# New tokens of a dilated attention layer: adding three patterns' probabilities by key on GpSimd, and turning seven tiles by transposes

### What is the reference?

```python
B_PATTERNS = ((128, 1), (512, 4), (2048, 16))

def dilated_sample(q, kc, vc, slopes):
    S = q.shape[1]
    W = kc.shape[1] - S
    outs, lses = [], []
    for gi, (w, r) in enumerate(B_PATTERNS):
        steps = jnp.arange(w // r + 1)
        idx = W + jnp.arange(S)[:, None] - r * steps[None, :]
        valid = idx >= 0
        idx = jnp.maximum(idx, 0)
        kg = kc[:, idx]
        vg = vc[:, idx]
        s = jnp.einsum('bshd,bskhd->bhsk', q[:, :, gi], kg).astype(jnp.float32) * HEAD_DIM ** -0.5
        s = s - slopes[gi][None, :, None, None] * (r * steps).astype(jnp.float32)
        s = jnp.where(valid[None, None], s, NEG)
        lse = jax.nn.logsumexp(s, axis=-1)
        p = jnp.exp(s - lse[..., None])
        outs.append(jnp.einsum('bhsk,bskhd->bshd', p.astype(vc.dtype), vg))
        lses.append(jnp.swapaxes(lse, 1, 2))
    return combine_groups(outs, lses)
```

### Which lines change?

GpSimd adds the probabilities of the three patterns, key by key, in five additions in place, after the exponential of the batch. TensorE then turns the seven tiles by one transpose each, and waits for these additions where it waited for the exponential. VectorE's and ScalarE's code stays.

```diff
+            def pattern_sums(b):
+
+                x = PSB[:, b % 2, :]
+                pool.wait_ge(S["sb_exp"], b + 1)
+                nc.gpsimd.tensor_tensor(x[:, 256:512], x[:, 256:512], x[:, R16:R16 + 256], ALU.add).then_inc(S["sb_add"], 1)
+                new = R16 + R4 + R1
+                nc.gpsimd.tensor_tensor(x[:, new:new + NEW], x[:, new:new + NEW], x[:, new + NEW:new + 2 * NEW], ALU.add).then_inc(S["sb_add"], 1)
+                pool.wait_ge(S["sb_add"], 5 * b + 1)
+                nc.gpsimd.tensor_tensor(x[:, 448:512], x[:, 448:512], x[:, R16 + R4:R16 + R4 + 64], ALU.add).then_inc(S["sb_add"], 1)
+                nc.gpsimd.tensor_tensor(x[:, 960:1024], x[:, 960:1024], x[:, R16 + R4 + 64:R16 + R4 + R1], ALU.add).then_inc(S["sb_add"], 1)
+                pool.wait_ge(S["sb_add"], 5 * b + 2)
+                nc.gpsimd.tensor_tensor(x[:, new:new + NEW], x[:, new:new + NEW], x[:, new + 2 * NEW:new + 3 * NEW], ALU.add).then_inc(S["sb_add"], 1)
             sample(0)
...
             sample(1)
+            pool.wait_ge(S["sb_stage"], 4)
+            pattern_sums(0)
+            pool.wait_ge(S["sb_add"], 5)
             for b in range(NEWB):
                 if b + 2 < NEWB:
                     sample(b + 2)
                 pool.wait_ge(S["sb_stage"], 2 * min(b + 3, NEWB))
+                if b + 1 < NEWB:
+                    pattern_sums(b + 1)
+                    pool.wait_ge(S["sb_add"], 5 * b + 10)
                 add(b // 2, b % 2)
...
             def sample_turn(b):
                 j = b % 2
-                pe.wait_ge(S["sb_exp"], b + 1)
+                pe.wait_ge(S["sb_add"], 5 * b + 5)
...
-                turned(PS[:, 5, 0:P], ((0, 0, P),))
-                turned(PS[:, 5, P:2 * P], ((0, P, P),))
-                turned(PS[:, 5, 2 * P:3 * P], ((0, 2 * P, P), (0, r4, P)))
-                turned(PS[:, 5, 3 * P:4 * P], ((0, 3 * P, P), (64, r1, 64), (0, r4 + P, P))).then_inc(S["sb_tr"], 1)
-                turned(PS[:, 6, 0:P], ((0, r4 + 2 * P, P),))
-                turned(PS[:, 6, P:2 * P], ((0, r4 + 3 * P, 64),))
-                turned(PS[:, 6, P:2 * P], ((64, r4 + 3 * P + 64, 64), (64, r1 + 64, 64)))
-                turned(PS[:, 6, 2 * P:3 * P], [(0, new + g * NEW, NEW) for g in range(NG)]).then_inc(S["sb_tr"], 1)
+                for c in range(4):
+                    ins = nc.tensor.transpose(PS[:, 5, c * P:(c + 1) * P], PSB[:, j, c * P:(c + 1) * P], IDN[:])
+                ins.then_inc(S["sb_tr"], 1)
+                for c in range(2):
+                    q = R16 + (2 + c) * P
+                    nc.tensor.transpose(PS[:, 6, c * P:(c + 1) * P], PSB[:, j, q:q + P], IDN[:])
+                new = R16 + R4 + R1
+                nc.tensor.transpose(PS[0:NEW, 6, 2 * P:3 * P], PSB[:, j, new:new + NEW], IDN[:]).then_inc(S["sb_tr"], 1)
```

More of the change, by code:

```diff
@@ L193, in program @@
             cA tsa sa_q sa_s sa_ttr sa_exp sa_es sa_p sa_tr sa_evA sa_evD sa_pv sa_out sa_outlo
-            home0 home1 home2 home3 home4 tsb sb_stage sb_zero sb_s sb_ttr sb_exp sb_p sb_tr sb_evA sb_evD sb_pv sb_os sb_otr sb_oh sb_ol
+            home0 home1 home2 home3 home4 tsb sb_stage sb_zero sb_s sb_ttr sb_exp sb_add sb_p sb_tr sb_evA sb_evD sb_pv sb_os sb_otr sb_oh sb_ol
             ka0 ka1 khalf kwh kwl turn rows_out copies""".split()
```

### Where does the old version spend its time?

The page is one execution under the profiler, slowest core; times in us unless marked ns, Lnnn a source line. Parts: engine busy times, 40 slices in busy tenths (PEclk is TensorE's granted clock), DMA queues, the critical chain, the costliest instruction groups (busy, mean ns, idle before and its releaser), DMA issues. The chain is left out here.

```text
span 2524.9 us, 41266 instructions
## 1 busy us (share of the span) xinstructions
PE 2448.5 (97%) x16803; PEld 2365.8 (94%) x16803; DVE 1005.2 (40%) x1899; ACT 656.5 (26%) x1243; POOL 366.0 (14%) x242
## 2 busy tenths in 40 slices
PE   8999899999999999999999998989999999999997
PEld 8888699999999999999999876789999999999997
DVE  6466536332222323335312377556322332232235
ACT  4345424211111111113110187233311110111123
POOL 3333101101100100101111110311101100101100
PEclk9999999999999999999999999999999999999999
DMA  4010214113111311311221234713113111312212
GB/s 176 21 53 28 79 51 139 42 37 118 44 35 48 116 32 51 112 33 54 80 71 46 78 98 143 260 34 117 43 42 114 42 42 50 108 37 64 98 35 86
DMA packets 64943, 186.70 MB, mean 74 GB/s; under 512 B 11289, under 2 KB 17817, under 8 KB 64057
## 3 DMA queue, kind: packets, MB, share of 16 engines
q1 hardware_dynamic: 63928, 180.46, 22.3%
q0 software_dynamic: 912, 4.85, 0.5%
HBM read 175.85 MB, written 44.70 MB: 87 GB/s over the span
## 5 line engine op out<-in xcount | busy, mean ns | idle before, releaser
L931 DVE TENSOR_TENSOR WL<-RAW,WH 128x1024 fp32r<-128x1024 f32 (+3 forms) x196 | 218.9, 1118 | 1140.8 <-ACT WH L613 1140.2
L1446 PE MATMUL PS<-XH,WH 128*128 128x384 f32 x2640 | 582.6, 328 | 2.7 <-DVE XL L958 1.4
L1446 PE MATMUL PS<-XL,WH 128*128 128x384 f32 x2640 | 581.7, 328 | 0.0
L1446 PE MATMUL PS<-XH,WL 128*128 128x384 f32 x2640 | 581.7, 328 | 0.0
L613 ACT CAST WH<-RAW 128x1024 fp32r<-128x1024 f32 (+3 forms) x196 | 184.7, 944 | 1158.1 <-PE PS L1446 1142.3
L494 POOL TENSOR_TENSOR RAW<-RAW,GAIN 128x1024 f32<-128x1024 f32 x112 | 225.1, 2011 | 1629.1 <-DMA RAW<-in_w_gu 1383.5
L1446 PEld LDWEIGHTS PS<-XH,WH 128*128 128x128 f32 x2640 | 450.6, 188 | 3.7 <-DVE XL L958 1.7
L1446 PEld LDWEIGHTS PS<-XH,WL 128*128 128x128 f32 x2640 | 450.7, 188 | 0.0
L1446 PEld LDWEIGHTS PS<-XL,WH 128*128 128x128 f32 x2640 | 450.6, 188 | 0.0
L1446 PE MATMUL PS<-HL,WH 128*128 128x384 f32 (+1 forms) x1041 | 228.6, 327 | 0.0
L1446 PE MATMUL PS<-HH,WL 128*128 128x384 f32 (+1 forms) x1041 | 228.5, 327 | 0.0
(11 more groups left out here) (225 smaller groups left out, 2455.5 us busy)
## 6 DMA issues: line engine op xcount, KB each, us to landing
RAW<-in_w_gu SPq DMA_DIRECT2D x88, 512.0 KB, 3.6
out_bkS<-in_bk_in SPq DMA_DIRECT2D x8, 2032.0 KB
out_bvS<-in_bv_in SPq DMA_DIRECT2D x8, 2032.0 KB
RAW<-in_w_dn SPq DMA_DIRECT2D x32, 384.0 KB, 3.0
KC<-in_bk_in SPq DMA_DIRECT2D x8, 1536.0 KB, 7.9
VC<-in_bv_in SPq DMA_DIRECT2D x8, 1536.0 KB, 11.4
RAW<-in_w_dn SPq DMA_DIRECT2D x32, 320.0 KB, 2.8
XT<-in_xT SPq DMA_DIRECT2D x16, 544.0 KB, 4.9
```

What stands on the lines that cost most here:

```text
L931: nc.vector.tensor_tensor(lo[:, j, 0:nk * P], RAW[:, j, 0:nk * P], hi[:, j, 0:nk * P].bitcast(F32), ALU.subtract).then_inc(S["wl"], 1)
L1446: ins = mm(PS[:, 3 * j + c, 0:width], w[:, j, k * P:(k + 1) * P], x(k, a, width), start=(k == 0 and n == 0), stop=(k == nk - 1 and n == 2))
```

### What were the times without the change?

| | |
|---|---|
| median of 3 runs | 2527.97 us (2525.99 to 2528.22) |
| profiled execution's own time | 2526.71 us |
| its span | 2524.9 us |
| PE busy | 2448.5 us (97%) |
| DVE / ACT / POOL busy | 1005.2 / 656.5 / 366.0 us |
| stretch 1599 to 1622 us: PE / DVE / ACT / POOL busy of 23 us | 21.61 / 14.61 / 6.84 / 8.10 |
| granted clock from 1566 to 1645 us | 1.00 |
| granted clock from 1645 to 1664 us | 0.90 |

### Did it help?

New time over old: 1.0029, so close to no change.

| | before | after |
|---|---|---|
| median (11 runs each) | 2528.26 us (2525.99 to 2530.69) | 2535.33 us (2532.63 to 2539.61) |
| ratio to before, 95% interval | | 1.0029 [1.0022, 1.0037] |
| profiled execution's own time, its span | 2526.71, 2524.9 us | 2538.03, 2536.2 us |
| first scores of the new tokens to the first matmul of the output projection | 1564.21 to 1663.79: 99.58 us | 1566.86 to 1674.54: 107.68 us |

The kernel is slower by 7.1 us, 0.29%. In the profiled execution, which with 2538.03 us lies above the median, the changed stage is 8.1 us longer. The 2.65 us by which it begins later lie ahead of the changed code; over the six kernels profiled here its start lies between 1562.1 and 1566.9 us, so they are not put down to the change.

A forecast was written before the change was run, and what follows sets the result against it. VectorE's score passes and ScalarE's exponential and eviction, tied with TensorE in one round, were taken to set the rounds. About 0.1 us gained in each of eight rounds, with GpSimd's additions hidden, gave 2527.0 us, range 2523.5 to 2530.5.

The forecast's parts named there:

- the saved time is not on the path: New tokens' eight rounds: about 2.5 us of TensorE work a round goes, but eviction and values stay where they are.
- The 0.1 us a round: Expected gain in each of the eight new-token rounds; 19 us in all only if TensorE set them.
- the round that was read: Round before the change where both ways tie: merge rows end at 1622.47, eviction at 1622.61, values start at 1622.65 us.
- VectorE's way: VectorE's score passes, then ScalarE's exponential and eviction, releasing the values; called longer still where VectorE makes a low part.
- the last round wins nothing: Last turn, alone before the values, ends at 1653.94; VectorE, busy with other things, copies the tiles only at 1654.83 us.
- GpSimd's additions are hidden: Five additions after the exponential, estimated 2 to 3 us, run during TensorE's values; that batch's turn comes some 6 us later.
- the turn starts later: Only in the first round might the additions delay the turn, within the slack before VectorE is done.
- the freed TensorE time would be neutral: In the eight rounds, about 2.5 us less TensorE work each was expected to leave eviction and values where they are.
- The lower clock: TensorE's longer idle lowers its clock; with GpSimd additions well over 5 us as alternative: 2 us a round, 2542 us; slower 0.08.

### Why was the prediction wrong?

The main cause: the kernel is 7.1 us slower (2528.26 to 2535.33 us, ratio 1.0029 [1.0022, 1.0037]) because the shorter turn (TensorE's step that brings the probabilities to keys on partitions) leaves TensorE idle for 2.3 to 3.5 us in every round, and after five of those gaps its granted clock falls from the upper to the lower of its two levels (2.4 and 1.2 GHz), so that the work that does set the end runs slowly: the 48 instructions that multiply the probabilities with the cached values took up to 2.79 us for 1.52, two merge rows (TensorE's part in merging the prompt's patterns) 3.68 for 1.97. With the short turn alone and no additions the kernel took 2534.44 us; with the additions alone 2528.8; with the whole change and 2.5 us of dummy matmuls a round 2529.76, with dummy transposes 2528.17.

- **That the saved time is not on the path: right.** The forecast was that about 2.5 us of TensorE work a round goes and that nothing is won, since the values wait for ScalarE's eviction, which stands behind the next batch's exponential. From the turn's start to that of the merge rows it is 0.91 us where it was 3.19 (the forecast's 28 matmuls are 28 instructions, of 14 matmuls). The rounds in which the clock held took 10.82, 11.87 and 11.86 us, against 10.82, 11.85 and 11.85 before. The 0.1 us a round that was expected did not come either. One reading was too broad: outside the round that was read, VectorE's way was taken to be longer still, but three of the others tie as well (TensorE's idle time 0.18 to 0.19 us, against 0.9 to 1.2 in three more).
- **That the last round wins nothing: right in its reason.** VectorE still copied the turned tiles after they were there. But the round itself came out 1.2 us longer, for the clock: with the short turn alone, where the clock held in this round, it took 10.24 us against 10.21 before.
- **That GpSimd's additions are hidden: right in seven rounds, wrong by 0.8 us in the first.** They were forecast at 2 to 3 us; 0.73 for the 256 columns and 0.32 for each of the four others, they are through in about 1.8 us, some 4 us before the turn needs them. For the first round the forecast asked only whether the turn starts later; what counted was that three of VectorE's multiplications beside the additions became slower, from 0.23 to 0.67 us for one and from 0.35 to 0.63 for the other two, 0.72 us in all on the way to the next exponential.
- **The step that failed: that the freed TensorE time would be neutral.** The lower clock was named as the strongest way to the other side, at 2 us a round and 2542 us (eight such rounds would be 16 us, 2544), but it had no term in the sum, and slower was given only 8 chances in 100. The runs showed that after five of the eight gaps the clock fell, at 1.15 to 1.57 us each, while after three it held and nothing was lost: about 7 us in all. The clock of 1.00 from 1566 to 1645 us in the profile before held with TensorE busy for 21.61 of 23 us, and the change took that to about 17. The same profile had a warning, if not a clear one: in TensorE's gap of 5.11 us ahead of the output projection the clock fell (0.90 for 1645 to 1664 us), and the six matmul instructions behind it took 2.18 us, later ones 1.16; its gap of 3.16 us in the first round was followed by no fall.

Measured from one batch's values to the next, the five slowed stretches sum to 1.46 + 1.55 + 1.56 + 1.15 + 1.57 = 7.29 us, and the first round's 0.78 and 0.03 elsewhere make the 8.10 us of the profiled stage. Which gaps are followed by a fall is not the same for equal gaps: 2.44 to 2.46 us of idle time were followed by none in three rounds and by one in a fourth; the two of about 3.5 us were both followed by one. The gaps of 2.27 and 2.31 us were each followed by a fall as well, so the length alone does not tell; with the short turn alone the clock fell in partly other rounds than after the change. What else decides it stays open.

The Trainium skill (TensorE: Matmul & The Clock Gate, "Part 1: The HAM clock gate") describes a clock that is halved by default and that activity releases, and lists gaps between bursts of matmuls as what brings the half rate back. The traces here agree: every fall in the rounds after the change stands behind a gap, the sixteen matmul instructions of a merge row took 1.97 to 1.98 us at the lower level and 1.09 at the upper, and with the gaps filled the rounds from 1599 to 1645 us kept 1.00.

### What carries over to other kernels?

Before work is taken off TensorE where another engine sets the pace, look at what becomes of the freed time: if it is a gap, its price can be the slower clock of the critical matmuls behind it, and here that turned a change worth nothing into a loss of 7 us. Taking TensorE work away would pay here only with the wait behind it shortened too, the eviction that stands behind the next exponential on ScalarE; no run tried that. A cheap test is to put the removed time back as dummy work: if the time returns and the granted clock with it, the gap was the cost and not the new code.

### What did the runs show of the hardware that was not expected?

- Dummy work made the changed kernel faster: with 20 matmul instructions more a round it took 2529.76 instead of 2535.33 us.
- Transposes kept the granted clock up as plain matmuls did: with 21 dummy transposes a round, as with ten dummy matmuls, it was 1.00 from 1577 to 1645 us, where after the change it was 0.92 to 0.93.
- A VectorE operation with both inputs in SBUF took 0.67 us for 0.23 beside a GpSimd addition, while its products with one input in PSUM kept their time (1.61 us for two, before and after) where they partly overlapped the same additions. The Trainium skill (GPSIMD Engine Reference, "1. Specifications") lists GpSimd's SBUF interfaces as shared with VectorE, with contention for instructions with two SBUF inputs; the traces agree, in that it took 0.67 to 0.68 us in the four kernels with the additions and 0.23 in the two without, but no run here varied only where the inputs lie.
